# First quad of the up-projection: its sums and combinations in another order on every engine, three of its products in two pieces, and an order of its own for the copies and taps of the second quad

## The chip, the cores and the metric

The kernel runs on one core of one Trainium2 chip. A core has TensorE (PE in the profile: matrix products into PSUM, with weight loads shown as PEld), VectorE (DVE), ScalarE (ACT), GpSimd (POOL) and SyncE (SP, which here only issues DMAs), each with its own instruction queue, worked off in order; they meet through semaphores. The metric is device time in microseconds, the median over several executions.

## The reference, cut to what matters

```python
for l in range(DEPTH):                      # DEPTH = 2, D_MODEL = 1024, SEQ = 512, D_FF = 2816
    ...                                     # mixer: p = rmsnorm(x) @ w_in, two head groups, mixed
    x = x + mixed @ w_out[l]
    h = _rmsnorm(x, g_ffn[l])
    z = _dwconv_centred(h @ w_up[l], conv_w[l], conv_b[l])   # three taps along the sequence
    z_gate, z_val = jnp.split(z, [D_FF], axis=-1)
    x = x + (jax.nn.silu(z_gate) * z_val) @ w_down[l]
return _rmsnorm(x, g_final)
```

All in float32. The change lies where `mixed @ w_out` ends and `h @ w_up` begins, once in each of the two layers.

## The kernel before, in words

Everything is kept transposed: a tile of x is 128 channels by 512 tokens, and x has eight, 0 to 7. The kernel splits each matmul operand in a high part, rounded to the type fp32r, and a low part, the rest, and each product is three matmuls: high by high, high by low, low by high. For weights ACT makes the high part (`split_hi`, `high`, L717 and L970) and POOL the low part (`low`, L591), one slab of 128x1024 at a time; four slots (`w_hi`, `w_lo`) are used in turn, so a slab can be split only when the product that used its slot is done. For x ACT makes `xg_hi` (`gain_hi`, L726, with the gain of the norm multiplied in) and DVE `xg_lo` (`gain_lo`, L1187). ACT squares the tile (L730), DVE adds the squares up (`add_square`, L1198).

The output projection makes its tiles m = 0 to 7 on PE (three 128x512 matmuls per block at L1655 to L1657), in the order 0 and 1, 2, 3, 4 and 5, 6, 7. DVE adds each into x (`add_to_x`, L1424).

The up-projection runs in quads: two output tiles of the gate and two of the value half, by Strassen's method in Winograd's form, seven products in place of eight. With the channel tiles in pairs k = 0 to 3 (tiles 2k and 2k+1) and the tokens in halves, the moving operands are four blocks of x, of which three are used alone (b11, b21, b22), and four combinations T1 to T4; the weights are `A11`, `A12`, `A22` and the sums `S1` to `S4`. A product (`product`, L1941 to L1944) runs over the four pairs, each pair six matmuls of 128x256, 24 in all. The sums S1 to S4 are made by DMAs that add into SBUF, issued by POOL (`add_s1` to `add_s4`, L625 to L650). T1 to T4 are made once in a layer, pair by pair: ACT scales the two tiles (`scale_pair`, L952), POOL combines them in four instructions (`combine`, L611 to L616), ACT makes the high parts (`t_high`, L959 and L961), DVE the low parts (`t_low`, L1430 and L1434). `combine(k)` works in the buffers that `t_low(k - 1)` reads, so it waits for that.

The first quad of a layer has an order of its own (`FIRST_ORDER`: A11, A12, S4, S1, S2, A22, S3), since T1 to T4 are not there yet; between A12 and S4 PE spreads the sum of squares over the partitions (L1704), which waits for all eight tiles. All orders are written out by hand, engine by engine. Before the change, per tile m: DVE adds it into x, makes its low part, adds its square, and behind tiles 3, 4 and 6 makes T's low parts of pairs 0, 1 and 2. On PE the product A11 waits until seven tiles have their low part, A12 for all eight; S1 and S2 wait pair by pair, and A22 follows when the first result is added up (`first_c11`). Behind its products each quad is copied (ACT, `copy`, L1035), added up and scaled by DVE into four PSUM banks (`add_c11` and the others, `scale`), and convolved: ACT the middle tap (`centre`, L1021) and silu (L1026), DVE the outer taps (`taps`, L1503), gate and low part. While quad q is multiplied, ACT and DVE convolve quad q - 1 (`quad_step`). In the second quad the product S2 waits for the copies of S1 and A11 (`has_copied(2)`), which stand in ACT's queue among the convolution of the first quad.

SP loads the weights, each load behind the low part that frees its buffer; the load for S2 of the second quad waits for T's last low parts (`load_first_part`).

Of the kernel before, what the change touches and what calls it, by code (L numbers as in the profile page):

```python
# [30 lines left out]
D, S, DEPTH = 1024, 512, 2  # L31
# [102 lines left out]
def encoder(nc, xT, slabs, rank_w, gate_w, gate_b, spatial_w, spatial_b, ln_gb, gains, gla_gain, conv, consts, outT):  # L134
    with ExitStack() as ctx:
# [432 lines left out]
        def _(pool):  # L568
# [103 lines left out]
            for L in range(DEPTH):  # L672
# [7 lines left out]
                add_s2(L, 0)  # L680
                low(L, N_OUT + 7, raw(3))
                combine(L, 1)
# [7 lines left out]
                low_of_quad(L, 0, S1_)  # L690
                combine(L, 3)
                low_of_quad(L, 0, S2_)
# [20 lines left out]
        def _(act):  # L713
# [91 lines left out]
            with act.Fori(0, DEPTH) as L:  # L805
# [157 lines left out]

                def out_tile(m):
                    emit(m, m, L * 2 + 1, (x_done, L * NX + m + (1 + RING)), False, ffn_sq, S if m % 2 else H)
# [109 lines left out]

                def last_step(d):
# [28 lines left out]
                for m in range(RING):  # L1105
# [30 lines left out]
                high_a12(1)  # L1136
                copy(0, S3_, 1, p1_copy)
                for d in range(LAST + 1):
                    if d > 0:
                        first_highs(d)  # L1140
                    for q in PART_QUADS[d]:
                        if q:
                            quad_step(d, q)
# [38 lines left out]
        def _(dve):  # L1182
# [49 lines left out]
            with dve.Fori(0, DEPTH) as L:  # L1232
# [282 lines left out]
                def convolve(q):  # L1515

                    if q:
                        add_c12(q)
                        scale(q, 0)
                    taps(q, 1)  # L1520
                    if q:
                        scale(q, 2)
# [7 lines left out]
                    quad_low(q, 1)  # L1530

# [15 lines left out]
                def quad_step(d, q):  # L1547
                    if q > PART_QUADS[d][0]:
                        convolve(q - 1)
# [8 lines left out]
                for m in range(KT):  # L1558
                    add_to_x(L * NU + (N_OUT + m), m, m % RING)
                    gain_lo(m, L * 2 + 1, S if m % 2 else H)  # L1560
                    add_square(m, L * 2 + 1, m % 2, ffn_sq)
                    if m in (3, 4, 6):
                        t_low(m // 2 - 1 if m > 3 else 0)
# [87 lines left out]
        def _(pe):  # L1651
# [59 lines left out]
            for L in range(DEPTH):  # L1711
# [219 lines left out]
                def product(bank, unit, moving, first, ready=None, lead=0):  # L1931

                    slab_wait(unit)
                    for k in range(KP):
                        if ready is not None:
                            pe.wait_ge(ready, lead + k + 1)
# [9 lines left out]
                    last.then_inc(acc_ready, counted(unit))  # L1946
# [13 lines left out]
                def first_products():  # L1960
# [3 lines left out]

                    tile_added(5)
# [8 lines left out]
                    product(3, unit_of(0, S1_), t1, True, t1_ready, L * KP)  # L1974
                    pe.wait_ge(copied, L * QUADS * COPIES + 1)
                    product(1, unit_of(0, S2_), t2, False, t_ready, L * KP)
                    pe.wait_ge(c11_added, L * QUADS + 1)
                    product(0, unit_of(0, A22_), t4, True)
# [183 lines left out]
```

## Time and profile before

| | us |
|---|---|
| median of 3 runs (1094.24 to 1096.06) | 1094.91 |
| the profiled execution | 1096.63 |
| its span, first to last instruction | 1094.8 |
| PE busy in it | 1068.6 |
| mean granted TensorE clock | 0.990 of full speed |

The profiled execution is 1.83 us longer than its span and 1.72 us longer than the median. A view of the trace names an instruction by its line, its engine, what it writes and reads, and how long its engine stood idle before it and for whom. PEclk is the TensorE clock that was granted, 1.00 for 2.4 GHz and 0.50 for 1.2 GHz.

### The profile page before, as it was taken

To read this page: it belongs to the slowest core of one execution; us is meant where nothing else is said; L and a number is where in the kernel's file an instruction comes from. 1 tells how busy PE (TensorE), PEld (TensorE's weight loads), DVE (VectorE), ACT (ScalarE), POOL (GpSimd) and SP (SyncE) were. 2 spreads that over 40 slices of the span, in tenths; PEclk is the share of its full clock that TensorE was granted. 3 is DMA by queue.
4 is the path that set the end of the run, shared out by engine and by line. 5 is a ranking of instruction groups with operands and counts; after the bars stand their busy time and mean duration, and the time that the engine had idled before them with its cause. 6 is when DMAs were issued, how large, how long until landed. Compare 5 with 4: busy or idle time off the path is not lost.

```text
span 1094.8 us, 19163 instructions
## 1 busy us (share of the span) xinstructions
PE 1068.6 (98%) x6924; PEld 962.2 (88%) x6924; DVE 612.1 (56%) x922; ACT 589.9 (54%) x828; POOL 722.7 (66%) x388
## 2 busy tenths in 40 slices
PE   9999999899999999999999999979999999999997
PEld 7788887899899989998878888869989998899986
DVE  5726757657345731676636368566661676136654
ACT  7835445566366633675548344456753674257641
POOL 5334237887899957995534332669869995789940
PEclk9999999899999999999999999999999999999999
DMA  8332245587689657972522222647659976689502
GB/s 303 94 96 78 61 145 141 161 182 205 177 207 238 180 167 165 212 172 95 179 82 79 82 73 78 181 107 200 173 151 252 225 176 192 154 193 227 159 20 78
DMA packets 49779, 168.08 MB, mean 154 GB/s; under 512 B 5776, under 2 KB 8592, under 8 KB 49680
## 3 DMA queue, kind: packets, MB, share of 16 engines
q1 hardware_dynamic: 36304, 119.61, 35.0%
q0 software_dynamic: 12672, 46.14, 22.9%
q8 instruction: 55, 0.90, 0.3%
q10 hardware_dynamic: 704, 1.07, 0.3%
q14 instruction: 44, 0.36, 0.1%
HBM read 141.64 MB, written 2.10 MB: 131 GB/s over the span
## 4 chain that ended last, share of the span: by engine, by line
PE 91%; DVE 4%; ACT 2%; issue 2%; POOL 1%; DMA 1%; SPq 0%; DVEq 0%; ACTq 0%
PE acc L1941 14%; PE acc L1944 14%; PE acc L1943 14%; PE acc L1655 12%; PE acc L1656 12%; PE acc L1657 12%; PE acc L1782 3%; PE acc L1784 3%; PE acc L1783 3%; DVE arena L1503 1%; PE sides L1752 1%; PE sides L1870 1%; PE sides L1854 1%; DMA x<-xT 1%; PE sides L1860 1%
## 5 line engine op out<-in xcount | busy, mean ns | idle before, releaser
L591 POOL TENSOR_TENSOR w_lo<-w_raw,w_hi 128x1024 fp32r<-128x1024 f32 x108 | 277.9, 2644 | 50.5 <-ACT w_hi L970 34.5
L601 POOL TENSOR_TENSOR w_lo<-w_raw,w_hi 128x1024 fp32r<-128x1024 f32 x52 | 125.2, 2414 | 202.6 <-ACT w_hi L717 202.6
L1941 PE MATMUL acc<-xg_hi,w_hi 128*128 128x256 f32 x688 | 198.1, 288 | 12.4 <-DVE xg_lo L1187 7.8
L1943 PE MATMUL acc<-xg_lo,w_hi 128*128 128x256 f32 x688 | 196.7, 286 | 0.0
L1944 PE MATMUL acc<-xg_hi,w_lo 128*128 128x256 f32 x688 | 196.7, 286 | 0.0
L1655 PE MATMUL acc<-feat_hi,w_hi 128*128 128x512 f32 (+1 forms) x484 | 185.3, 383 | 1.0 <-DVE feat_lo L1439 1.0
L1656 PE MATMUL acc<-feat_lo,w_hi 128*128 128x512 f32 (+1 forms) x484 | 185.0, 382 | 0.0
L1657 PE MATMUL acc<-feat_hi,w_lo 128*128 128x512 f32 (+1 forms) x484 | 184.9, 382 | 0.0
L1941 PE MATMUL acc<-t_hi,w_hi 128*128 128x256 f32 x528 | 151.0, 286 | 4.1 <-ACT arena L1035 4.1
L1944 PE MATMUL acc<-t_hi,w_lo 128*128 128x256 f32 x528 | 150.8, 286 | 0.0
L1943 PE MATMUL acc<-t_lo,w_hi 128*128 128x256 f32 x528 | 150.8, 286 | 0.0
L1941 PEld LDWEIGHTS acc<-xg_hi,w_hi 128*128 128x128 f32 x688 | 134.2, 195 | 14.4 <-DVE xg_lo L1187 8.2
L1503 DVE SCALAR_TENSOR_TENSOR arena<-sides,conv_sb,arena 128x511 f32<-128x511 f32 x176 | 131.3, 746 | 17.7 <-DVE arena L1503 4.4
L1943 PEld LDWEIGHTS acc<-xg_lo,w_hi 128*128 128x128 f32 x688 | 134.3, 195 | 0.6 <-issue 0.5
L1944 PEld LDWEIGHTS acc<-xg_hi,w_lo 128*128 128x128 f32 x688 | 134.2, 195 | 0.0
L591 POOL TENSOR_TENSOR w_lo<-arena,w_hi 128x1024 fp32r<-128x1024 f32 x44 | 115.4, 2630 | 19.5 <-ACT w_hi L970 19.5
L717 ACT ACTIVATE w_hi<-w_raw 128x1024 fp32r<-128x1024 f32 x62 | 66.2, 1071 | 111.7 <-PE acc L1657 75.8
L970 ACT ACTIVATE w_hi<-w_raw 128x1024 fp32r<-128x1024 f32 x100 | 104.8, 1054 | 35.0 <-PE acc L1944 19.3
L1655 PEld LDWEIGHTS acc<-feat_hi,w_hi 128*128 128x128 f32 x484 | 91.0, 188 | 19.2 <-DVE feat_lo L1439 1.8
L1941 PEld LDWEIGHTS acc<-t_hi,w_hi 128*128 128x128 f32 x528 | 102.8, 195 | 4.5 <-ACT arena L1035 4.5
L1657 PEld LDWEIGHTS acc<-feat_hi,w_lo 128*128 128x128 f32 x484 | 91.0, 188 | 17.8
L1656 PEld LDWEIGHTS acc<-feat_lo,w_hi 128*128 128x128 f32 x484 | 91.0, 188 | 17.4
(194 smaller groups left out, 2155.5 us busy)
## 6 DMA issues: line engine op xcount, KB each, us to landing
w_raw<-slabs SPq DMA_DIRECT2D x144, 512.0 KB, 4.3
arena<-slabs SPq DMA_DIRECT2D x32, 512.0 KB, 4.4
mixer_sb<-slabs SPq DMA_DIRECT2D x26, 512.0 KB, 5.4
arena<-slabs POOLq DMA_DIRECT2D x24, 512.0 KB, 6.2
w_raw<-slabs POOLq DMA_DIRECT2D x20, 512.0 KB, 7.0
second_s<-slabs SPq DMA_DIRECT2D x12, 512.0 KB, 5.4
second_s<-arena POOLq DMA_DIRECT2D x12, 512.0 KB, 7.9
mixer_sb<-w_raw POOLq DMA_DIRECT2D x10, 512.0 KB, 8.3
```

Source lines behind the costliest of these rows:

```text
L591: pool.tensor_tensor(lo, source, hi.bitcast(F32), ALU.subtract).then_inc(lo_done, counted(unit))
L601: pool.tensor_tensor(w_lo[:, w], w_raw[:, w], w_hi[:, w].bitcast(F32), ALU.subtract).then_inc(lo_done, 1)
L717: act.activation(w_hi[:, w], w_raw[:, w], ACT.Copy).then_inc(hi_done, 1)
L970: act.activation(weights(unit)[0], source, ACT.Copy).then_inc(hi_done, counted(unit))
L1503: dve.scalar_tensor_tensor(out=to, in0=of, scalar=conv_sb[:, bass.ds(coef + tap, 1)], in1=to, op0=ALU.mult, op1=ALU.add).then_inc(tapped[j ...
L1655: pe.matmul(out, wh, ah, start=first, stop=False)
L1656: pe.matmul(out, wh, al, start=False, stop=False)
L1657: return pe.matmul(out, wl, ah, start=False, stop=last)
L1782: pe.matmul(acc[t][:, :], ah, wh, start=(k == 0), stop=False)
L1941: pe.matmul(out, wh, xh, start=(first and k == 0 and r == 0), stop=False, skip_group_check=True)
L1943: pe.matmul(out, wh, xl, start=False, stop=False, skip_group_check=True)
L1944: last = pe.matmul(out, wl, xh, start=False, stop=(k == KP - 1), skip_group_check=True)
```

## The change

On DVE, the low parts of T for pair 0 move from behind tile 3 to behind tile 2, those of pair 1 from behind tile 4 to ahead of it, and those of pair 2 from behind tile 6 to behind tile 7; tiles 4 and 5 are both added into x ahead of their low parts and squares. ACT makes T's high parts of pair 1 ahead of the slab A11, makes the high parts of tiles 4 to 7 apart from their squares (`out_gain`, `out_square`), and has the slab S2 ahead of `scale_pair(3)`. POOL combines pair 1 ahead of the low part of the slab for tile 7 and pair 3 behind the slab S2. On PE, A11 and A12 wait pair by pair, and S1, S2 and A22 run over pairs 0 to 2 first and over pair 3 later, behind all three. In the second quad ACT has its own order (`second_step`) and DVE too (`first_convolve`).

```diff
@@ POOL
                 add_s2(L, 0)
+                combine(L, 1)
                 low(L, N_OUT + 7, raw(3))
-                combine(L, 1)
...
                 low_of_quad(L, 0, S1_)
+                low_of_quad(L, 0, S2_)
                 combine(L, 3)
-                low_of_quad(L, 0, S2_)
@@ ACT
+                t_high(1)
                 high_a11(0)
-                out_tile(4)
-                t_high(1)
+                out_gain(4)
                 high_a12(0)
-                out_tile(5)
+                out_gain(5)
                 scale_pair(2)
-                out_tile(6)
+                out_square(4)
+                out_square(5)
+                out_gain(6)
                 high_s4(0)
+                out_square(6)
                 t_high(2)
-                out_tile(7)
                 high_s1(0)
+                out_gain(7)
+                out_square(7)
+                high_s2(0)
                 scale_pair(3)
                 copy(0, A11_, 1, u3_copy)
-                high_s2(0)
...
+                centre(0, 0)
                 copy(0, S3_, 1, p1_copy)
+                centre(0, 2)
+                second_step()
...
+                def second_step():
+
+                    high_s2(1)
+                    centre(0, 1)
+                    copy(1, S1_, bank_of(1)[0], p5_copy)
+                    high_a22(1)
+                    silu(0, 0)
+                    copy(1, A11_, 1, p1_copy)
+                    centre(0, 3)
...
@@ DVE
+                def first_convolve():
+
+                    taps(0, 0)
+                    taps(0, 1)
+                    scale(0, 3)
+                    gate(0, 0)
...
-                for m in range(KT):
+                def out_add(m):
                     add_to_x(L * NU + (N_OUT + m), m, m % RING)
...
+                for m in range(RING):
+                    out_add(m)
+                    out_low(m)
+                    out_square(m)
+                    if m == 2:
+                        t_low(0)
+                t_low(1)
+                out_add(4)
+                out_add(5)
...
+                out_add(7)
+                out_low(7)
+                out_square(7)
+                t_low(2)
@@ PE
-                    pe.wait_ge(xg_ready, L * 16 + KT + 7)
-                    product(1, unit_of(0, A11_), b11, True)
-                    pe.wait_ge(xg_ready, L * 16 + KT + 8)
-                    product(0, unit_of(0, A12_), b21, True)
+                    product(1, unit_of(0, A11_), b11, True, ready=token_tile(0))
+                    product(0, unit_of(0, A12_), b21, True, ready=token_tile(1))
...
-                    product(3, unit_of(0, S1_), t1, True, t1_ready, L * KP)
+                    product(3, unit_of(0, S1_), t1, True, early, t1_pair)
...
-                    product(0, unit_of(0, A22_), t4, True)
+                    product(0, unit_of(0, A22_), t4, True, early)
+                    product(3, unit_of(0, S1_), t1, False, late, t1_pair)
+                    product(1, unit_of(0, S2_), t2, False, late, t_pair)
+                    product(0, unit_of(0, A22_), t4, False, late)
```

DVE, from the addition of tile 6 into x (its accumulator is acc2) to the addition of tile 7 (acc3), before. `xg_lo<-x` is a tile's low part, `sides<-sides,arena` the adding of a square, `xg_lo<-mixer_sb` and `t_lo<-arena` are T's low parts of pair 2:

```order
L1424 TENSOR_TENSOR x<-x,acc2 128x512 [waits acc_ready]
L1186 REGISTER_ALU
L1187 ISA [waits xg_hi_done]
L1187 SCALAR_TENSOR_TENSOR xg_lo<-x,gains_sb,xg_hi 128x256
L1198 TENSOR_TENSOR sides<-sides,arena 128x512 [waits ssq_added,sq_done]
L1430 TENSOR_TENSOR xg_lo<-mixer_sb,xg_hi 128x256 [waits t1_hi_done]
L1434 SCALAR_TENSOR_TENSOR t_lo<-arena,t_hi 128x768 [waits t_hi_done]
L1423 REGISTER_ALU
L1424 TENSOR_TENSOR x<-x,acc3 128x512 [waits acc_ready]
```

The same stretch and what follows it, after:

```order
L1461 TENSOR_TENSOR x<-x,acc2 128x512 [waits acc_ready]
L1223 REGISTER_ALU
L1224 ISA [waits xg_hi_done]
L1224 SCALAR_TENSOR_TENSOR xg_lo<-x,gains_sb,xg_hi 128x256
L1235 TENSOR_TENSOR sides<-sides,arena 128x512 [waits ssq_added,sq_done]
L1460 REGISTER_ALU
L1461 TENSOR_TENSOR x<-x,acc3 128x512 [waits acc_ready]
L1223 REGISTER_ALU
L1224 ISA [waits xg_hi_done]
L1224 SCALAR_TENSOR_TENSOR xg_lo<-x,gains_sb,xg_hi 128x512
L1235 TENSOR_TENSOR ssq<-sides,arena 128x512 [waits ssq_added,sq_done]
L1467 TENSOR_TENSOR xg_lo<-mixer_sb,xg_hi 128x256 [waits t1_hi_done]
```

T's low parts of pair 2 have moved from ahead of tile 7 to behind its square.

POOL, from the low part of the slab S4 of the first quad to that of A22, before (the four lines from `mixer_sb<-arena` on are `combine(3)`; the low part from `arena` is S1, that from `second_s2` is S2):

```order
L591 TENSOR_TENSOR w_lo<-w_raw,w_hi 128x1024
L625 DMA w_raw<-slabs 128x1024
L591 TENSOR_TENSOR w_lo<-arena,w_hi 128x1024
L611 TENSOR_TENSOR mixer_sb<-arena 128x256
L613 TENSOR_TENSOR arena<-arena,mixer_sb 128x256
L615 TENSOR_TENSOR arena<-arena 128x256
L616 TENSOR_TENSOR arena<-arena 128x256
L591 TENSOR_TENSOR w_lo<-second_s2,w_hi 128x1024
```

and after:

```order
L591 TENSOR_TENSOR w_lo<-w_raw,w_hi 128x1024
L625 DMA w_raw<-slabs 128x1024
L591 TENSOR_TENSOR w_lo<-arena,w_hi 128x1024
L591 TENSOR_TENSOR w_lo<-second_s2,w_hi 128x1024
L611 TENSOR_TENSOR mixer_sb<-arena 128x256
L613 TENSOR_TENSOR arena<-arena,mixer_sb 128x256
L615 TENSOR_TENSOR arena<-arena 128x256
L616 TENSOR_TENSOR arena<-arena 128x256
```

The slab S2 has changed places with `combine(3)`; the low part of A22 is the next row in both.

ACT, in the second quad from its slab A22 (`waits acc_ready,a22_loaded`) to the copy of its product A11 (`arena<-acc1`), before. `scaled2` and `scaled3` belong to `centre(0, 2)` and `centre(0, 3)`, `tapped0` to the silu, which comes with a table load:

```order
L970 ACTIVATE w_hi<-w_raw 128x1024 [waits acc_ready,a22_loaded]
L1021 ISA [waits scaled2]
L1021 ISA
L1021 ACTIVATE arena<-sides,conv_sb 128x512
L1025 ISA
L1026 ACT_TABLE_LOAD
L1026 ACTIVATE sides<-arena 128x512 [waits tapped0]
L1021 ISA [waits scaled3]
L1021 ISA
L1021 ACTIVATE arena<-sides,conv_sb 128x512
L1034 REGISTER_ALU
L1035 ACTIVATE arena<-acc1 128x512 [waits acc_ready]
```

and after:

```order
L980 ACTIVATE w_hi<-w_raw 128x1024 [waits acc_ready,a22_loaded]
L1035 ISA
L1036 ACT_TABLE_LOAD
L1036 ACTIVATE sides<-arena 128x512 [waits tapped0]
L1044 REGISTER_ALU
L1045 ACTIVATE arena<-acc1 128x512 [waits acc_ready]
```

Both centres have left the place: `centre(0, 2)` stands further ahead, `centre(0, 3)` behind the copy. The table load and the silu are still ahead of it.

## Rows read from the trace of the kernel before

**Rows 1.** The page: busy time, share and instructions of each engine.
```profile
PE 1068.6 (98%) x6924; PEld 962.2 (88%) x6924; DVE 612.1 (56%) x922; ACT 589.9 (54%) x828; POOL 722.7 (66%) x388
```

**Rows 2.** PE's waits, whole span: line, releaser, us in total, times, longest.
```profile
PE acc L1941 <- DVE xg_lo L1187: 7.8, 2, 3.9
PE acc L1941 <- issue: 4.6, 2, 2.3
PE acc L1941 <- ACT arena L1035: 4.1, 2, 2.1
```

**Rows 3.** Timeline of PE, first layer: start us, us, engine, line, [idle before <-releaser].
```profile
189.38 0.39 PE L1657 MATMUL acc<-feat_hi,w_lo 128*128 128x512 f32 x1
192.06 0.36 PE L1941 MATMUL acc<-xg_hi,w_hi 128*128 128x256 f32 x1 [2.30 <-issue]
...
194.89 0.28 PE L1944 MATMUL acc<-xg_hi,w_lo 128*128 128x256 f32 x1
199.06 0.58 PE L1941 MATMUL acc<-xg_hi,w_hi 128*128 128x256 f32 x1 [3.89 <-DVE xg_lo L1187]
...
228.52 0.28 PE L1944 MATMUL acc<-xg_hi,w_lo 128*128 128x256 f32 x1
230.86 0.38 PE L1941 MATMUL acc<-t_hi,w_hi 128*128 128x256 f32 x1 [2.07 <-ACT arena L1035]
```

**Rows 4.** Stretches, both layers: busy us (x) of each engine, PEclk, DMA.
```profile
199.10:205.10 6.00, 6.00 (x25) 5.58 (x26) 0.80 (x2) 3.65 (x6) 5.27 (x6) 0.50 0.56 128
232.50:235.80 3.30, 3.30 (x18) 3.30 (x17) 1.30 (x2) 1.86 (x4) 3.30 (x2) 0.50 0.94 250
735.60:741.40 5.80, 5.36 (x25) 5.36 (x26) 0.99 (x2) 3.62 (x6) 4.58 (x5) 0.53 0.60 141
```

**Rows 5.** Timeline of DVE, first layer: start us, us, line, operands, idle before.
```profile
168.05 0.69 DVE L1424 TENSOR_TENSOR x<-x,acc 128x512 f32<-128x512 f32 x1 [0.43 <-PE acc L1657]
170.18 3.61 DVE L1187 SCALAR_TENSOR_TENSOR xg_lo<-x,gains_sb,xg_hi 128x512 fp32r<-128x512 f32 x1 [1.45 <-ACT xg_hi L726]
...
188.46 0.75 DVE L1187 SCALAR_TENSOR_TENSOR xg_lo<-x,gains_sb,xg_hi 128x512 fp32r<-128x512 f32 x1 [1.06 <-ACT xg_hi L726]
...
196.52 0.67 DVE L1424 TENSOR_TENSOR x<-x,acc 128x512 f32<-128x512 f32 x1
```

**Rows 6.** Timeline of POOL, first layer, same columns.
```profile
167.57 2.42 POOL L591 TENSOR_TENSOR w_lo<-w_raw,w_hi 128x1024 fp32r<-128x1024 f32 x1
169.92 0.87 POOL L632 DMA_DIRECT2D second_s<-arena  x1
170.53 2.70 POOL L591 TENSOR_TENSOR w_lo<-w_raw,w_hi 128x1024 fp32r<-128x1024 f32 x1
...
190.15 0.72 POOL L611 TENSOR_TENSOR mixer_sb<-arena 128x256 f32<-128x256 f32 x1 [4.51 <-ACT arena L952]
...
193.21 2.57 POOL L591 TENSOR_TENSOR w_lo<-w_raw,w_hi 128x1024 fp32r<-128x1024 f32 x1
...
199.68 2.37 POOL L591 TENSOR_TENSOR w_lo<-arena,w_hi 128x1024 fp32r<-128x1024 f32 x1 [3.08 <-ACT w_hi L970]
...
215.94 1.20 POOL L625 DMA_DIRECT2D arena<-slabs  x1
216.55 3.03 POOL L591 TENSOR_TENSOR w_lo<-w_raw,w_hi 128x1024 fp32r<-128x1024 f32 x1
```

**Rows 7.** Timeline of ACT, first layer, same columns.
```profile
170.48 1.32 ACT L952 ACTIVATE arena<-x,gains_sb 128x512 f32<-128x512 f32 x2
...
227.73 1.28 ACT L1026 ACT_TABLE_LOAD   x1
...
230.23 0.58 ACT L1035 ACTIVATE arena<-acc 128x512 f32<-128x512 f32 x1
```

**Rows 8.** Line L632 (POOL), the one sum issued at 212.97: issue and landing.
```profile
L632 POOL DMA_DIRECT2D mixer_sb<-w_raw x1: 884/884/884, 213.0 to 213.0; - x1
...
DMA to landing us min/median/max: 8.8/8.8/8.8
```

More of the change, by code:

```diff
@@ L962, in t_high, with out_gain, out_square @@
                                    scale=-1.0).then_inc(t_hi_done, 1)
+                def out_gain(m):
+                    act.wait_ge(x_done, L * NX + m + (1 + RING))
+                    on_its_own(act)
+                    gain_hi(m, L * 2 + 1, S if m % 2 else H)
+                def out_square(m):
+                    act.wait_ge(ssq_added, (L * 2 + 1) * KT + m - 1)
+                    on_its_own(act)
+                    square(m, L * 2 + 1, m % 2, ffn_sq)
                 def out_tile(m):
@@ L1074, in quad_step @@
                         high_down(d, 2)
+                def second_step():
[6 more added lines that the diff above has]
+                    centre(0, 3)
+                    high_s3(1)
+                    high_s4(1)
+                    feat_high(0, 0)
+                    silu(0, 1)
+                    copy(1, S2_, 1, u2_copy)
+                    high_s1(2)
+                    feat_high(0, 1)
+                    high_a11(2)
+                    copy(1, S3_, 1, u3_copy)
+                    high_a12(2)
                 def last_step(d):
@@ L1530, in convolve @@
                     quad_low(q, 1)
+                def first_convolve():
[3 more added lines that the diff above has]
+                    gate(0, 0)
+                    taps(0, 2)
+                    quad_low(0, 0)
+                    taps(0, 3)
+                    gate(0, 1)
+                    quad_low(0, 1)
                 def convolve_last(q):
@@ L1929, in _, with product @@
                             project(j, feat)
-                def product(bank, unit, moving, first, ready=None, lead=0):
+                def product(bank, unit, moving, first, pairs=range(KP), ready=None):
                     slab_wait(unit)
-                    for k in range(KP):
+                    for k in pairs:
                         if ready is not None:
-                            pe.wait_ge(ready, lead + k + 1)
+                            pe.wait_ge(*ready(k))
                         for r in range(2):
@@ L1945, in product @@
                                              skip_group_check=True)
-                    last.then_inc(acc_ready, counted(unit))
+                    if pairs[-1] == KP - 1:
+                        last.then_inc(acc_ready, counted(unit))
                 def tokens(odd, half):
@@ L1963, in tile_added, with token_tile, t1_pair, t_pair @@
                         pe.wait_ge(x_done, L * NX + RING + m + 1)
+                    def token_tile(odd):
+                        return lambda k: (xg_ready, L * 16 + KT + (2 * k + odd + 1))
+                    def t1_pair(k):
+                        return t1_ready, L * KP + (k + 1)
+                    def t_pair(k):
+                        return t_ready, L * KP + (k + 1)
+                    early, late = range(KP - 1), range(KP - 1, KP)
                     tile_added(5)
-                    pe.wait_ge(xg_ready, L * 16 + KT + 7)
-                    product(1, unit_of(0, A11_), b11, True)
-                    pe.wait_ge(xg_ready, L * 16 + KT + 8)
-                    product(0, unit_of(0, A12_), b21, True)
+                    product(1, unit_of(0, A11_), b11, True, ready=token_tile(0))
+                    product(0, unit_of(0, A12_), b21, True, ready=token_tile(1))
                     pe.wait_ge(o_gated, L * 4 + 2)
```

27 lines of the change are left out of this document (17 added, 10 removed).

## The prediction, made blind

> **What bounds the kernel now.** I began with the busy times: PE is busy for 1068.6 us of the span of 1094.8 [rows 1], so PE sets the time, and a change can only give back what PE waits or runs slowly. PE's waits come next [rows 2]: three places, each met once in each layer, 3.9, 2.3 and 2.05 us. The timeline places them [rows 3]. The first is ahead of A11 of the first quad (192.06), the second ahead of A12 (199.06, for the low part of tile 7), the third ahead of S2 of the second quad (230.86, for a copy by ACT). Between first and last matmul of A11 lie 23 steps in 2.83 us, so a matmul of 128x256 costs 0.12 us, a pair 0.72, a product 2.88; a 128x512 costs twice a step, 0.24. From start to start the three waits are then 2.45, 4.05 and 2.2 us, 8.7 in a layer. The stretches show what follows [rows 4]: from 199.1 to 205.1, behind the second wait, the granted clock is 0.50, and again from 232.5 to 235.8, behind the third; the second layer shows 0.53 in the stretch at 735.6. Half of that time is lost, 3.0 and 1.7 us, 4.7 in a layer. So the first quad and what hangs on it cost 13.4 us in each layer, 26.8 in all: nothing more can be won here.
>
> Why the second wait: tile 7's matmuls were issued by 189.38 [rows 3], yet DVE added the tile into x only at 196.52 [rows 5]. It stood in its own queue, behind T's low parts.
>
> **The change part by part.** No matmul, weight slab, DMA or elementwise operation is added or removed; all of it is order and waits. I work on the time axis of the first layer, with PE free at 189.6 as before, since nothing ahead of that on PE moves.
>
> *Waits of A11 and A12 by pairs.* A11 starts at once, at 189.6: its pairs 0 to 2 need tiles 0, 2 and 4. A12's last pair asks for the low part of tile 7 at 189.6 + 7 x 0.72 = 194.7. The first wait is gone (2.45 saved), if tiles 4 to 6 are in time.
>
> *DVE's order.* T's low parts of pair 0 now stand ahead of the addition of tile 3. They need T's high part, which ACT has by 168.5, and by then POOL is at a low part of its own, 167.57 to 169.99 [rows 6]. Here the rows matter most: a DVE operation with two operands in SBUF does not run beside POOL's. The low part of a tile takes 0.75 us when POOL is quiet (188.46) and took 3.61 at 170.18, where it ended 0.56 us after POOL's [rows 5, 6]. So tile 3 is added at about 170.8 in place of 168.05. PE doesn't need that tile yet; ACT's high part, square and `scale_pair(1)` follow it, and `scale_pair(1)` ends at about 170.8 + 0.7 + 0.2 + 0.6 + 0.5 + 1.3 = 174.1 in place of 171.8 [rows 7]. Then T's low parts of pair 1 and the additions of tiles 4 and 5 follow at about 180 to 182, each with one more collision. Tile 6 comes at about 188 and tile 7 at 192 (196.5 before). ACT makes tile 7's high part behind `t_high(2)` and the slab S1, by about 194.0. DVE then needs 0.75 us, but POOL has just issued a DMA and starts the low part of S1 at the same time. This is the position of 170.18: POOL's DMA issue at 169.92, DVE's start at 170.18, POOL's low part at 170.53 [rows 5, 6]. I take the same outcome: DVE is held until 196.4 and the low part is there at 197.2, a wait of 2.5 us ahead of A12's last pair. If DVE gets through, there is none.
>
> The Trainium skill ("SBUF — State Buffer", section "Who interferes with whom") says of this lock that whichever instruction issues first holds it to its end. The rows differ: at 170.18 DVE started 0.35 us ahead of POOL's operation and ended after it. By the rule the low part of tile 7 would go first; what that gives is the first rival.
>
> *POOL's order.* `combine(1)` now stands ahead of tile 7's slab and waits for `scale_pair(1)`: 174.1. From there to the low part of A22 POOL has three combinations at 3.06 (190.15 to 193.21 [rows 6]), 9.2; seven low parts at 2.42, 16.9; three DMA issues at 1.2 (issue and low part together take 3.64 at 215.94 to 219.58, so the issue 1.2), 3.6. Sum 29.7: A22 is ready at 203.8 at the earliest. Before, POOL had 4.51 and 3.08 us to spare here [rows 6]; now there is none. DVE's operations get in between, and `combine(3)` waits for T's low parts of pair 2, which stand behind tile 7: I put 2.4 on that, so 206.2. PE asks for A22 at 189.6 + 5.76 (A11, A12) + 0.4 (the spread) + 2.88 (S4) + 4.32 (three pairs each of S1 and S2) = 203.0. The two waits (A12's last pair and A22) are not added: whichever comes, PE reaches A22 at 203.8 to 206.2, 0.8 to 3.2 us late. I take 3.2, since both the DVE collision and the POOL chain lead there.
>
> *The pieces.* S1's last pair needs T of pair 3, and comes now 6.5 us later than in one piece; this hides `combine(3)` and `t_low(3)`. The price: S3 needs the copy of S2, and on ACT the slab S1 of the second quad (1.0) and the copy of S1 (0.5) stand ahead of that copy (0.6), all behind S1's last piece; PE has only 1.44 us of last pieces for these 2.1. A new wait of 0.7.
>
> *The second quad.* ACT's copy of A11 stood behind two centres, a table load of 1.28 and a silu, and came at 230.23 [rows 7]; with one centre behind it and one moved ahead, it comes before PE asks for it. That takes the third wait away (2.2). What is late next is POOL: a low part with a DMA issue ahead takes 3.64, PE's product 2.88, and such an issue stands ahead of A11, A12, S2 and A22 of this quad. Counted from the end of S1's last piece, which frees the slot, the low part of the new S1 is there at 1.05 + 2.5 = 3.6 and A22's at 3.6 + 4 x 3.64 = 18.2; PE asks for S1 at 1.44 + 0.7 + 2.88 = 5.0 and for A22 at 5.0 + 4 x 2.88 = 16.5. So 1.6 us of new waits, in short ones ahead of A12, S2 and A22. Bounds: 0, if POOL is early, and 3, if it has nothing in hand (4 x 0.76).
>
> *The clock.* Both half-clock stretches came behind waits [rows 3, 4], the second behind a single one of 2.2 us. New waits are 3.2 + 0.7 + 1.6 = 5.5 us, in pieces, within some 35 us. I take one stretch like the shorter one, 1.7 us; ends: none, and both as before, 4.7.
>
> **Sum.** Per layer 13.4 - 5.5 - 1.7 = 6.2, for two layers 12.4. Span 1094.8 - 12.4 = 1082.4; the profiled execution 1096.6 - 12.4 = 1084.2, and as the median lies 1.7 lower, 1082.5. With the kinder and the harsher ends of the terms (new waits 4 to 6.5, clock 1.7 to 3.4) this case runs from 1077.5 to 1088.
>
> **Rivals.**
> *DVE goes first.* If DVE's short operations pass ahead of POOL's where they issue first, A12 doesn't wait and A22 waits 1.6: new waits 3.9, none above 1.6, and the clock stays. 13.4 - 3.9 = 9.5 per layer: 1075.9. For it: at 192 the queues are close. Against it: 170.18.
> *The waits only move.* DVE loses a collision at tile 5 or 6 as well, PE's wait ahead of A12 nears 4 us again with POOL's wait on top: 7 us of waits, and both half-clock stretches (4.7): 1.7 saved per layer, 1091.5.
> *Given back later.* PE comes to the second and third quad 6 us earlier, but their weights may not: the DMA share was 0.94 at 232.5 [rows 4]. All of it back: 1094.9. Against it: the share was 0.56 from 199 to 205, so there is room ahead.
> *Slower: ACT behind the sum S2.* In the second quad ACT now makes the slab S2 ahead of the centre and of two copies that PE waits for. That slab waits for a DMA sum, issued at 212.97 and landed 8.8 us later, at 221.8 [rows 8]. If it comes a microsecond later than that, at 222.8, then slab (1.0), centre (0.8), copy of S1 (0.5), slab A22 (1.0), table load and silu (1.8) and the copy of A11 (0.6) end at 228.5, and S2 waits 5 us where I have 0.7; with both half-clock stretches the layer has 5.5 + 4.3 + 4.7 = 14.5 in place of 13.4: 2.2 us slower in all, 1097.1. It decides from a landing at about 222.5. Against it: with POOL's chain ahead by 3 us the sum is issued near 210.
> That the edit doesn't take effect is not a case: the order is written out by hand.
>
> **How the numbers follow.** A measurement of this kernel can tell about 0.2%, 2.2 us. Forecast 0.55 (1077.5 to 1088); DVE first 0.20; waits move 0.14, of which 0.03 lies within 2.2 us of no change; given back 0.05; slower 0.06. Faster 0.55 + 0.20 + 0.11 = 0.86, same 0.08, slower 0.06. The range 1071 to 1091.5 leaves out the last two cases, the top of the third (0.04) and the tail of the second (0.03).
>
> **What would show it.** A11 must start within 0.3 us of tile 7's last matmul. A wait ahead of A12's last pair for `xg_lo`, or ahead of A22 for POOL's `w_lo`, shows the lock and the chain; a wait of 0.7 ahead of S3 for a copy, and short waits for `w_lo` in the second quad, the rest; the copy of A11 must no longer release PE. The stretches must show at most one half-clock piece of some 3.4 us per layer. I am wrong if PE's waits in the first quad stay above 6 us per layer, if the clock falls twice, or if PE waits in the third quad or later.

## The result, and the profile after

Five executions of the changed kernel on the chip gave a median of 1089.5 us (1089.23 to 1090.92), five of the kernel before, on the same chip, 1095.24. The ratio is 0.9949, with a 95% interval from 0.9935 to 0.9964: faster by 5.7 us, beyond the 0.2% that can be told from no change. The forecast was 1082.5, a gain of 12.4. The profiled executions differ by 7.1 us in their spans (1094.8 and 1087.7).

The page of the changed kernel, the row that answers to [rows 1], and PE's waits over the whole span (line, releaser, us in total, times, longest), which answer to [rows 2]:

```profile
PE 1064.4 (98%) x6924; PEld 956.8 (88%) x6924; DVE 613.1 (56%) x922; ACT 589.9 (54%) x828; POOL 721.4 (66%) x388
```
```profile
PE acc L2013 <- DVE xg_lo L1224: 10.9, 2, 5.5
PE acc L2013 <- ACT arena L1045: 1.4, 2, 0.7
...
PE acc L2013 <- POOL w_lo L591: 1.0, 4, 0.3
```

The wait for `issue` (4.6) is gone, and that for ACT has shrunk from 4.1 to 1.4. But the wait for `xg_lo`, the low part of a tile by DVE, has grown from 7.8 to 10.9. The timeline of PE in the first layer, in the columns of [rows 3], shows where:

```profile
189.74 0.39 PE L1729 MATMUL acc<-feat_hi,w_lo 128*128 128x512 f32 x1
189.97 0.28 PE L2013 MATMUL acc<-xg_hi,w_hi 128*128 128x256 f32 x1
...
194.88 0.28 PE L2016 MATMUL acc<-xg_hi,w_lo 128*128 128x256 f32 x1
200.62 0.58 PE L2013 MATMUL acc<-xg_hi,w_hi 128*128 128x256 f32 x1 [5.46 <-DVE xg_lo L1224]
...
215.46 0.28 PE L2016 MATMUL acc<-t_hi,w_lo 128*128 128x256 f32 x1
216.43 0.39 PE L2013 MATMUL acc<-t_hi,w_hi 128*128 128x256 f32 x1 [0.68 <-ACT arena L1045]
...
228.53 0.35 PE L2013 MATMUL acc<-t_hi,w_hi 128*128 128x256 f32 x1 [0.33 <-POOL w_lo L591]
...
231.81 0.36 PE L2013 MATMUL acc<-t_hi,w_hi 128*128 128x256 f32 x1 [0.19 <-POOL w_lo L591]
...
274.29 0.50 PE L1727 MATMUL acc<-feat_hi,w_hi 128*128 128x512 f32 x1 [0.49 <-DVE feat_lo L1476]
```

A11 starts right behind tile 7's last matmul. A12's last pair, however, waits from 194.88 to 200.62 for tile 7's low part: two waits have become one, nearly as long. S3 waits 0.68 us, the second quad has two short waits for POOL, and the wait of 2.07 for a copy in the second quad is gone. From tile 7's last matmul to the first matmul of the down product are 84.55 us (189.74 to 274.29); before, from 189.38 to the same matmul at 277.73, 88.35. So the first layer gains 3.8 us; between the same marks of the second layer it is 3.6 (87.78 before, 84.18 after). The stretches (columns as in [rows 4]) show the clock:

```profile
200.62:204.43 3.81, 3.81 (x12) 2.78 (x13) 3.05 (x5) 1.39 (x2) 1.76 (x3) 0.50 0.11 23
733.40:737.00 3.60, 3.23 (x9) 2.20 (x10) 2.94 (x6) 1.39 (x2) 1.26 (x2) 0.53 0.23 44
233.00:236.00 3.00, 3.00 (x28) 3.00 (x27) 2.21 (x4) 1.92 (x3) 3.00 (x3) 1.00 1.00 296
```

One stretch at the lower level (0.50, 1.2 GHz) is left in each layer, behind the long wait; that in the second quad [rows 4] is at 1.00 now.

Why is tile 7's low part late? The timelines of DVE and POOL (columns as in [rows 5, 6]):

```profile
184.05 4.31 DVE L1224 SCALAR_TENSOR_TENSOR xg_lo<-x,gains_sb,xg_hi 128x512 fp32r<-128x512 f32 x1 [0.28 <-ACT xg_hi L726]
...
193.18 0.68 DVE L1461 TENSOR_TENSOR x<-x,acc 128x512 f32<-128x512 f32 x1
195.27 5.30 DVE L1224 SCALAR_TENSOR_TENSOR xg_lo<-x,gains_sb,xg_hi 128x512 fp32r<-128x512 f32 x1 [1.42 <-ACT xg_hi L726]
```
```profile
183.78 0.89 POOL L637 DMA_DIRECT2D arena<-slabs  x1 [0.30 <-POOL w_lo L591]
184.38 2.73 POOL L591 TENSOR_TENSOR w_lo<-mixer_sb,w_hi 128x1024 fp32r<-128x1024 f32 x1
186.75 1.05 POOL L611 TENSOR_TENSOR mixer_sb<-arena 128x256 f32<-128x256 f32 x1
187.88 1.08 POOL L613 TENSOR_TENSOR arena<-arena,mixer_sb 128x256 f32<-128x256 f32 x1
...
194.45 0.88 POOL L625 DMA_DIRECT2D w_raw<-slabs  x1
195.06 2.66 POOL L591 TENSOR_TENSOR w_lo<-arena,w_hi 128x1024 fp32r<-128x1024 f32 x1
197.38 2.63 POOL L591 TENSOR_TENSOR w_lo<-second_s,w_hi 128x1024 fp32r<-128x1024 f32 x1
```

Tile 7 was added at 193.18 (196.52 before), and its low part was issued at 195.27 and took 5.30 us, where it takes 0.75 alone. It ended at 200.57, half a microsecond behind the second of two low parts of POOL, those of the slabs S1 (from 195.06) and S2 (from 197.38, ended 200.01). Tile 5's low part, at 184.05, was held in the same way through the low part of A12 and the first instruction of `combine(2)` (to 187.80), and ended at 188.36, within the row of the second. The forecast had DVE lose to one operation of POOL; here it lost to two, twice. The experiments ask why.

### The profile page after: what moved, and what is told of

Same layout as the page of the kernel before. It is cut to its first block, busy times and chain, and to the rows that moved or that the text cites. A ratio compares the mean times of both kernels' runs of the same rounds, so it can differ in the third digit from the quotient of the medians.

```text
span 1087.7 us, 19165 instructions
## 1 busy us (share of the span) xinstructions
PE 1064.4 (98%) x6924; PEld 956.8 (88%) x6924; DVE 613.1 (56%) x922; ACT 589.9 (54%) x828; POOL 721.4 (66%) x388
## 4 chain that ended last, share of the span: by engine, by line
PE 84%; DVE 4%; POOL 4%; issue 4%; ACT 3%; DMA 1%; SPq 0%; DVEq 0%; ACTq 0%; POOLq 0%
PE acc L2013 12%; PE acc L2016 12%; PE acc L2015 12%; PE acc L1727 11%; PE acc L1728 11%; PE acc L1729 11%; PE acc L1854 3%; PE acc L1856 3%; PE acc L1855 3%; POOL w_lo L591 2%; DVE arena L1540 1%; DVE xg_lo L1224 1%; PE sides L1824 1%; PE sides L1942 1%; PE sides L1926 1%
## 5 line engine op out<-in xcount | busy, mean ns | idle before, releaser
L2013 PE MATMUL acc<-xg_hi,w_hi 128*128 128x256 f32 x688 | 197.2, 287 | 10.9 <-DVE xg_lo L1224 10.9
```

The source lines that it names most:

```text
L2013: pe.matmul(out, wh, xh, start=(first and k == 0 and r == 0), stop=False, skip_group_check=True)
```

## The experiments

The kernel before was measured beside each kernel on the same chip. Its medians there run from 1094.67 to 1095.91 us, so times of kernels from different experiments compare to about a microsecond.

### Which part of the change brought the gain

*The second quad's orders alone*, on the kernel before: `second_step` on ACT and `first_convolve` on DVE, first quad as before.

```diff
+                centre(0, 0)
                 copy(0, S3_, 1, p1_copy)
+                centre(0, 2)
+                second_step()
...
+                    if q == 1:
+                        first_convolve()
```

> The kernel before with the second quad's own order on ACT and DVE alone; the first quad is as before. The wait ahead of S2 of the second quad (2.2 us from start to start) and the half clock behind it (1.7) go, and at most 1.6 us of short waits for POOL's low parts come: 2.3 to 3.9 per layer, time 1087.5 to 1090.5. If this is right, nearly all that the change gains comes from its second quad and its first quad gains next to nothing. Rival: the second quad's order does nothing without the first quad's earlier sums, and the time stays within 2 us of 1095.

Measured 1088.19 us; the kernel before beside it 1095.91; ratio 0.9929 (0.9912 to 0.9945). This is within the first range: 7.7 us, at least as much as the whole change gains (the two intervals overlap, so that it is more is not shown). Its waits on PE:

```profile
PE acc L1978 <- DVE xg_lo L1210: 6.7, 2, 3.9
PE acc L1978 <- issue: 4.6, 2, 2.3
```

The two old waits of the first quad stand as before, but for 1.15 us less ahead of A12 in the second layer, where A11 itself ran at a granted clock of 0.52 (726.60 to 728.80). In the second quad nothing is left, not even for POOL.

*The first quad's part alone*: the changed kernel with `second_step`, `first_convolve` and the moved centres taken out.

> The changed kernel with the second quad on ACT and DVE as before: the change's first quad alone. From the waits of the changed kernel (5.6 ahead of A12 and 0.85 ahead of S3 from start to start, and 1.9 of half clock, where before had 6.5 and 3.0) it should save about 1.2 per layer, 1093.5. From the difference between the changed kernel and the second quad's order alone (1.3 the other way) it should save nothing or cost up to 2: 1095 to 1098. The forecast's own terms for this part (6.5 + 3.0 - 3.9 = 5.6 per layer) give 1085.

Measured 1094.44, before 1095.61; ratio 0.9986 (0.9977 to 0.9996). A gain of 1.2 us in two layers, between the two figures that I gave: half of what was counted from the waits, and a tenth of what the forecast's terms give. So the miss lies in the first quad. The two gains add up to 8.9, and the change has 5.7. The waits for POOL in the second quad (0.33 and 0.19 us idle in a layer, 1.6 from start to start in two layers), which neither part alone shows, are half of the difference. The wait ahead of S3 is no part of it, since the first quad's part alone waits 0.68 there too. Some of the rest may be a clock stretch that both parts gained: in the first layer of the first quad's part alone the wait of 2.06 ahead of S2 of the second quad stands, but the clock behind it is 1.00 (231.20 to 236.00), where before had 0.50.

### Is it POOL that holds DVE, and what does the hold cost

*POOL's order undone at one place* of the changed kernel: `combine(3)` ahead of the slab S2, as before.

```diff
                 low_of_quad(L, 0, S1_)
-                low_of_quad(L, 0, S2_)
                 combine(L, 3)
+                low_of_quad(L, 0, S2_)
```

> The changed kernel with one part undone: on POOL the combination of pair 3 stands again ahead of the low part of the slab S2 in the first quad. Theory A (DVE's low part of tile 7 is held as long as POOL has its next operation ready, here two low parts of 2.4 us each one behind the other): the combination waits for DVE, so POOL stands still behind the low part of S1, the low part of tile 7 comes some 2.4 us earlier, PE's wait ahead of the last pair of A12 falls from 5.5 to about 3.0 us, and about 1 us of that comes back as a wait ahead of S2 or A22, since the slab S2 is later. Time 1086 to 1088. Rival C (tile 7 is late by its own queue, POOL does not matter): the wait stays at 5.4 and the time at 1089.5 or above.

Measured 1085.48, before 1095.91; ratio 0.9905 (0.9889 to 0.9922), 4 us faster than the changed kernel and half a microsecond below the range. PE's wait for DVE:

```profile
PE acc L2013 <- DVE xg_lo L1224: 6.3, 2, 3.2
```

`combine(3)` waits for DVE, so POOL has nothing to run behind S1, and tile 7's low part, issued at 194.74, took 2.99 us and ended 0.55 behind S1's. Theory A holds; with POOL's next operation gone, DVE loses one operation, though the DMA issue still stands ahead of it.

*Tile 7 first*: the changed kernel with ACT's high part of tile 7 ahead of `t_high(2)` and the slab S1.

```diff
+                out_gain(7)
                 t_high(2)
                 high_s1(0)
-                out_gain(7)
                 out_square(7)
```

> The changed kernel with ACT's high part of tile 7 ahead of T's high parts of pair 2 and of the slab S1. It then comes at about 194.6, POOL can begin the low part of S1 only at about 196.7, and DVE's low part of tile 7 finds POOL at no operation of its own but the DMA issue: theory A says that it takes 0.75 us, PE's wait ahead of A12's last pair falls from 5.5 to about 0.6, and since all slabs on POOL come 1.7 us later, PE waits about 3.3 ahead of A22 or S2: time 1085 to 1087. Rival C (tile 7 is late for another reason): A12's wait stays above 2.

Measured 1084.76, before 1095.91; ratio 0.9897 (0.988 to 0.9913). DVE's row for tile 7, and the two waits of PE that came in exchange:

```profile
195.03 0.75 DVE L1224 SCALAR_TENSOR_TENSOR xg_lo<-x,gains_sb,xg_hi 128x512 fp32r<-128x512 f32 x1 [1.07 <-ACT xg_hi L726]
```
```profile
198.28 1.10 PE L1776 MATMUL sides<-ssq,ones_r 128*128 128x512 f32 x2 [1.46 <-DVE ssq L1235]
...
208.43 0.35 PE L2013 MATMUL acc<-t_hi,w_hi 128*128 128x256 f32 x1 [1.87 <-POOL w_lo L591]
```

Issued within a DMA issue of POOL (194.54 to 195.43), with no operation of POOL behind it until 196.98, the low part took 0.75 us. So tile 7 is not late by itself, and a DMA issue by itself does not hold DVE. The wait for A12 fell to 0.6; in the first layer 3.3 us of others came, as expected in size, though nearly half of it ahead of the spread, which I had not named. The time is a little below the range.

### When does DVE lose to two operations

Two low parts of POOL one behind the other do not always hold DVE through both. In the kernel before, DVE's rows 205.98 and 207.61 meet three of them:

```profile
205.98 1.70 DVE L1430 TENSOR_TENSOR xg_lo<-mixer_sb,xg_hi 128x256 fp32r<-128x256 f32 x1 [0.48 <-ACT xg_hi L959]
207.61 3.16 DVE L1434 SCALAR_TENSOR_TENSOR t_lo<-arena,t_hi 128x768 fp32r<-128x768 f32 x1
```
```profile
205.00 2.40 POOL L591 TENSOR_TENSOR w_lo<-second_s,w_hi 128x1024 fp32r<-128x1024 f32 x1
207.35 2.60 POOL L591 TENSOR_TENSOR w_lo<-w_raw,w_hi 128x1024 fp32r<-128x1024 f32 x1
209.90 3.13 POOL L591 TENSOR_TENSOR w_lo<-arena,w_hi 128x1024 fp32r<-128x1024 f32 x1
```

The first ended at 207.68, within the second low part's row, the second at 210.77, within the third's: each got its turn at the first border. What differs in the changed kernel is the DMA issue just ahead: here an instruction of `combine(3)` stands ahead of the first low part.

*The issue of the sum S1 moved* from ahead of the low part of S1 to behind that of S2.

```diff
-                add_s1(L, 1)
                 low_of_quad(L, 0, S1_)
                 low_of_quad(L, 0, S2_)
+                add_s1(L, 1)
```

> The changed kernel with POOL's DMA issue of the sum S1 of the second quad moved from ahead of the low part of S1 to behind that of S2. The two low parts still stand one behind the other, but begin about 0.6 us earlier, so that DVE's low part of tile 7 is issued while POOL is inside the first of them and no longer during the DMA issue between two. Theory A1 (an operation of DVE that is issued between two of POOL's loses twice; one issued inside an operation of POOL's goes at its end, as at 205.98 before): the low part of tile 7 is there at about 197.7, PE's wait ahead of A12's last pair is about 2.7 us, time about 1084. Theory A2 (as long as POOL's queue is full, DVE waits): it is there at about 200, the wait is 4.9, time about 1088.5.

Measured 1082.69, before 1095.91; ratio 0.9881 (0.9864 to 0.9897), nearly 7 us faster than the changed kernel. DVE and POOL:

```profile
194.90 2.24 DVE L1224 SCALAR_TENSOR_TENSOR xg_lo<-x,gains_sb,xg_hi 128x512 fp32r<-128x512 f32 x1 [1.42 <-ACT xg_hi L726]
```
```profile
194.24 2.36 POOL L591 TENSOR_TENSOR w_lo<-arena,w_hi 128x1024 fp32r<-128x1024 f32 x1
196.55 2.83 POOL L591 TENSOR_TENSOR w_lo<-second_s,w_hi 128x1024 fp32r<-128x1024 f32 x1
```

The low part ended at 197.14, half a microsecond behind the first of the two, and PE's wait was 2.4 us. Theory A2 (DVE waits while POOL's queue is full) falls. But two things were changed at once: the issue, and where in POOL's operation DVE came.

*The square first*: POOL is left alone, and DVE comes later, since ACT squares tile 7 before it makes its high part.

```diff
+                act.wait_ge(x_done, L * NX + 7 + (1 + RING))
+                out_square(7)
                 out_gain(7)
-                out_square(7)
```

> The changed kernel with ACT's square of tile 7 ahead of its high part, and nothing else: POOL's order and its DMA issue stay where they are. DVE's low part of tile 7 is then issued 0.6 us later, at about 195.9, when POOL is inside the low part of S1. Theory A1 (issued inside an operation of POOL's it goes at that operation's end; issued between two it loses both): it is finished at about 198.1, 2.5 us earlier than in the changed kernel though it is issued later, PE's wait ahead of A12's last pair falls from 5.5 to about 3.0, time about 1085.5. Theory A2 (while POOL has its next operation ready, DVE waits): the low part is finished at 200.6 as before, the wait stays at 5.5, time 1089.5.

Measured 1090.37, before 1095.61; ratio 0.9955 (0.9938 to 0.9971), the same as the changed kernel, and PE's wait for `xg_lo` is 10.9 again. Theory A1 (what counts is whether DVE is issued inside an operation of POOL or between two) falls too:

```profile
195.57 4.77 DVE L1225 SCALAR_TENSOR_TENSOR xg_lo<-x,gains_sb,xg_hi 128x512 fp32r<-128x512 f32 x1 [1.93 <-ACT xg_hi L726]
```
```profile
194.22 0.89 POOL L625 DMA_DIRECT2D w_raw<-slabs  x1
194.83 2.66 POOL L591 TENSOR_TENSOR w_lo<-arena,w_hi 128x1024 fp32r<-128x1024 f32 x1
197.15 2.63 POOL L591 TENSOR_TENSOR w_lo<-second_s,w_hi 128x1024 fp32r<-128x1024 f32 x1
```

DVE came 0.74 us into S1's row, 0.46 behind the end of the issue, and still lost both. So it is not where DVE comes that decides. Two theories were left: A3, that it is the DMA issue directly ahead of the first operation, and A5, that it is how long the second has been ready. ACT's slab S2 was finished 0.8 us before the border in the changed kernel and in this one, and 0.3 with the issue moved.

*Both issues moved*: that of S1 as above, and that of the first quad's S3, which stood ahead of the low part of A12.

```diff
-                add_s3(L, 0)
                 low_of_quad(L, 0, A12_)
                 combine(L, 2)
+                add_s3(L, 0)
```

> The kernel with the sum S1's issue moved (1082.7), and also the DMA issue of the sum S3 of the first quad moved from ahead of the low part of A12 to behind the combination of pair 2. DVE's low part of tile 5, which took 4.3 us from 183.7 because it was issued in that DMA issue, is then issued inside the low part of A12. Theory A1: it is finished at about 186.6 in place of 188.0, tiles 6 and 7 are added 1.4 us earlier, PE's wait ahead of A12's last pair falls from 2.4 to about 1.3, and of that a part comes back ahead of A22, which has POOL's chain in front: time 1080 to 1082.5. Theory A2: tile 5's low part still takes over 4 us and nothing moves.

Measured 1078.31, before 1095.61; ratio 0.9841 (0.9825 to 0.9858), below the range that I gave. Tile 5's low part and POOL's operations around it, and PE's waits for DVE:

```profile
184.22 2.51 DVE L1224 SCALAR_TENSOR_TENSOR xg_lo<-x,gains_sb,xg_hi 128x512 fp32r<-128x512 f32 x1 [0.30 <-ACT xg_hi L726]
```
```profile
183.55 2.63 POOL L591 TENSOR_TENSOR w_lo<-mixer_sb,w_hi 128x1024 fp32r<-128x1024 f32 x1
186.13 1.20 POOL L611 TENSOR_TENSOR mixer_sb<-arena 128x256 f32<-128x256 f32 x1
```
```profile
PE acc L2013 <- DVE xg_lo L1224: 1.4, 2, 0.7
```

Tile 5's low part takes 2.51 in place of 4.31 and ends at 186.73, at the first border, though `combine(2)` stands ready behind it as before. Everything behind it comes earlier, PE's waits for `xg_lo` are 0.7 each, and A22 comes no more than 0.25 us late for POOL.

*Another issue at the old place*: as both moved, but the issue of S3 directly ahead of the low part of S1.

```diff
                 combine(L, 2)
-                add_s3(L, 0)
                 low_of_quad(L, 0, S4_)
+                add_s3(L, 0)
                 low_of_quad(L, 0, S1_)
```

> The kernel with both DMA issues moved (1078.3), with the issue of the first quad's sum S3, harmless behind the combination of pair 2, moved on to directly ahead of the low part of S1. Theory A3 (an operation of POOL that follows directly on a DMA issue is followed by the next one without a gap, so DVE loses both; elsewhere DVE goes at the end of the first, wherever it was issued): the low part of tile 7, issued at about 193.7, is finished at about 198.8 in place of 195.9, PE's wait ahead of A12's last pair is 3.7 in place of 0.7, time 1084.5 to 1086. If it was something particular to the sum S1's issue, the low part is finished by 196.6, the wait is 1.3 and the time 1079.5.

*The slab S2 early*: as both moved, with ACT's slab S2 ahead of the square of tile 7.

```diff
+                high_s2(0)
                 out_square(7)
-                high_s2(0)
```

> The kernel with both DMA issues moved (1078.3), with ACT's slab S2 ahead of its square of tile 7. POOL's low part of S2 could then start 1.0 us before that of S1 ends, as in the changed kernel (0.8), where it was 0.4 with the issues moved. Theory A3 (the DMA issue directly ahead decides): nothing moves, tile 7's low part is finished at about 195.9, the wait stays at 0.7, time 1078 to 1079. Theory A5 (DVE goes between two operations of POOL only if the second has become ready late): the low part is held through S2, the wait is about 3, time 1083.

The first measured 1087.06 (before 1094.67; ratio 0.9931, 0.9916 to 0.9946), the second 1077.69 (ratio 0.9844, 0.9829 to 0.9859), a little below its range. DVE and POOL with the other issue, then DVE, POOL and ACT's slab S2 with that slab early:

```profile
193.12 5.32 DVE L1224 SCALAR_TENSOR_TENSOR xg_lo<-x,gains_sb,xg_hi 128x512 fp32r<-128x512 f32 x1 [1.42 <-ACT xg_hi L726]
```
```profile
192.30 0.87 POOL L637 DMA_DIRECT2D arena<-slabs  x1
192.91 2.68 POOL L591 TENSOR_TENSOR w_lo<-arena,w_hi 128x1024 fp32r<-128x1024 f32 x1
195.27 2.62 POOL L591 TENSOR_TENSOR w_lo<-second_s,w_hi 128x1024 fp32r<-128x1024 f32 x1
```
```profile
192.95 2.29 DVE L1224 SCALAR_TENSOR_TENSOR xg_lo<-x,gains_sb,xg_hi 128x512 fp32r<-128x512 f32 x1 [1.41 <-ACT xg_hi L726]
```
```profile
192.29 2.41 POOL L591 TENSOR_TENSOR w_lo<-arena,w_hi 128x1024 fp32r<-128x1024 f32 x1
194.65 2.83 POOL L591 TENSOR_TENSOR w_lo<-second_s,w_hi 128x1024 fp32r<-128x1024 f32 x1
```
```profile
192.73 1.04 ACT L980 ACTIVATE w_hi<-second_s 128x1024 fp32r<-128x1024 f32 x1
```

With another DMA issue in the same place the low part is held through both again (5.32 us), and PE's wait is 3.8. With S2 ready 0.9 us ahead of the border (ACT ended it at 193.77) and no issue there, DVE goes at the first border (2.29). A3 held both times, A5 fell. The time with the other issue came out a microsecond above the range: both layers ran on behind the wait at a granted clock of 0.50.

### What the two pieces are worth

*One piece*: the kernel with S1's issue moved, and the products S1, S2 and A22 over all four pairs at once, as before the change.

```diff
-                    product(3, unit_of(0, S1_), t1, True, early, t1_pair)
+                    product(3, unit_of(0, S1_), t1, True, ready=t1_pair)
...
-                    product(3, unit_of(0, S1_), t1, False, late, t1_pair)
-                    product(1, unit_of(0, S2_), t2, False, late, t_pair)
-                    product(0, unit_of(0, A22_), t4, False, late)
```

> The kernel with the sum S1's issue moved (1082.7), and the products S1, S2 and A22 of the first quad in one piece each, as before the change. S2 is then finished 0.7 us and a product earlier, so ACT copies it before PE asks for S3, and the wait of 0.7 ahead of S3 goes: 1081.3, if T's low parts of pair 3 are there in time (needed at about 204.7, there at 202.5; the other three at 207.6, there at 207.0). Rival (the pieces hide pair 3): PE waits a microsecond or more for pair 3 ahead of S1's or S2's last pair, and the time is 1083 or above.

Measured 1081.47, before 1095.61; ratio 0.9871 (0.9854 to 0.9887), 1.2 us below the kernel in two pieces, as expected: the wait ahead of S3 is gone and pair 3 was in time. But the waits and the stretch behind A12's wait in the first layer tell another story than the sum:

```profile
PE acc L2013 <- POOL w_lo L591: 2.4, 6, 0.5
```
```profile
197.70:201.00 3.30, 3.24 (x22) 2.76 (x23) 3.30 (x4) 1.85 (x3) 3.07 (x2) 1.00 0.07 25
```

POOL's waits are 1.2 us longer than with two pieces (1.2 there), which takes most of S3's 1.4 back, and the stretch ran at 1.00 where the other kernel had 0.54 (shown below); that alone is worth about 1.5. In the second layer, where both ran at 1.00, the marks lie 80.38 us apart in one piece and 80.47 in two. So the gain is not shown to be that of the pieces.

*One piece with both issues moved*:

> Both DMA issues moved and the products S1, S2 and A22 in one piece each. The wait of 0.7 ahead of S3 goes as it did in the kernel with one issue moved (1.2 for two layers there), if pair 3 is in time: PE needs T's low parts of S1 at about 203.4 (there at 201.3) and those of S2 at 206.3 (there at 205.8). Time 1077. Rival: pair 3 comes late now that the rest is earlier, PE waits 0.5 to 1 ahead of S2's last pair, time 1078 to 1079.

Measured 1077.92, before 1094.67; ratio 0.9846 (0.9833 to 0.9859). No wait for pair 3 came, yet the time is that of the two pieces (1078.31, and 1077.69 with S2 early): what S3 no longer waits, PE waits for POOL's low parts in the second quad, where POOL's steps of 3.6 us against PE's 2.88 are now the limit. Either form beats both kernels, by 17 us the one before and by some 11 the changed one.

## Why the prediction was right or wrong

*A11.* Right: it starts at 189.97, no wait.

*A12's last pair.* This is the step that failed. PE asked for it at 195.0, as forecast (194.7), and the collision was where I put it, at the DMA issue ahead of S1's low part. But I let DVE lose to one operation, as at 170.18 [rows 5, 6], and there POOL had nothing ready behind that one: the row could not show what a second would do. The change put a second behind it, by moving S2's slab ahead of `combine(3)`. The wait was 5.6 us from start to start, and I had 2.5, or 3.2 for whichever of A12 and A22 came last. This term alone is 2.4 us per layer, 4.8 of the 5.3 by which the spans' difference (7.1) stays behind the forecast (12.4). Where POOL had nothing ready behind S1's low part (`combine(3)` ahead of S2), the wait was 3.3 from start to start. So 2.3 of the 5.6 are the second operation's; for one operation 2.5 was somewhat low.

*DVE's order.* Wrong in the same way: "each with one more collision" was two for tile 5 (184.05), so tiles 6 and 7 were added at 189.68 and 193.18, not at 188 and 192. The rival in which the waits only move named this collision, and its 7 us of waits per layer nearly came (5.6, 0.85, and 0.5 and 0.35 for the short ones, from start to start). That is in part luck: it put 4 us ahead of A12 with POOL's wait on top, where A12 alone waited 5.6 and A22 not at all, and it kept both half-clock stretches, of which one went. So its 1091.5 lies above the measured time. By my own test I was wrong: the waits in the first quad, 5.6 and 0.85, are above 6 us.

*The Trainium skill's rule* ("SBUF — State Buffer", section "Who interferes with whom"), by which the one that issues first holds the ports to its end, again does not agree with the rows as they stand: at 184.05 DVE was issued 0.3 us ahead of the row of POOL's low part and ended behind the operation after it. But this row and that of 170.18 both stand behind a DMA issue, whose own row overlaps that of the low part by 0.3 us (184.38 to 184.67), so which of the two was first is not beyond doubt. The rival built on the rule, 1075.9, did not happen.

*POOL's chain.* A22's low part was there at 207.99, not by 206.2, since `combine(3)` stood until 202.51 waiting for DVE, which was held itself. PE, over five microseconds late by then, did not have to wait for it. With both issues moved the chain came earlier too (204.97), and A22 waited 0.25.

*The pieces.* Right in the wait: 0.7 forecast, 0.68 idle, 0.85 from start to start. What they hide is not shown: with one issue moved and with both, no wait for pair 3 came without them, and undoing them gained 1.2 us beside a change of the clock in one kernel and nothing in the other; the changed kernel itself was not run in one piece. One figure of this part is off, though no sum rests on it: S1's last pair comes six pairs later than in one piece, 4.3 us, not 6.5.

*The second quad.* Right in kind, and better in size: the copy releases PE no more, and the short waits were 0.33 and 0.19 (0.84 from start to start) where I had 1.6. The count of four steps of 3.64 each was too dear for POOL: in the first and the last the issue followed the low part at once, and they took 2.94 and 2.95 (215.49 to 218.43, 225.67 to 228.62); the two between took 3.62.

*The clock.* One stretch per layer, as forecast: 3.81 us at 0.50 in the first, 1.9 lost, and 1.6 in the second, for 1.7.

*Given back later and ACT behind the sum S2.* Neither came: PE waits 0.5 ahead of the down product, as before, and nowhere in the third quad.

*The rest.* Measured terms give 4.2 us for the first layer, the marks 3.8; some 0.4 there is in no term. The kinder end of the range does not follow from its own terms: new waits of 4 and a clock of 1.7 leave 7.7 per layer, 1079.5 and not 1077.5. The result lies past the other end, 1088.

## What to carry to other kernels

When a row shows an operation held once, ask what stood ready behind the holder: an engine order that puts a second ready operation there, behind a DMA issue, took the hold from 2.99 to 5.30 us here, with no instruction added. On two engines that get in each other's way, look where the DMA issues stand, not only at the operations; moving two issues by a few places was worth 11 us here, twice what the change gained. And measure the parts of a change apart: one part alone gained as much as the whole change here, and the whole hid that the other gave 1.2 us.

## What the runs showed of the hardware that I had not expected

In every row read around the first quad, a low part by POOL with a DMA issue directly ahead was followed by POOL's next operation, where that stood ready, without a turn for DVE; without an issue directly ahead, DVE's operation with two operands in SBUF got its turn at the first border. Held through two: 4.31 and 5.30 us (changed kernel), 4.77 (square first), 5.32 (other issue). Held through one, with the second ready: 1.70 and 3.16 (before), 2.24, 2.51 and 2.29. The rows behind an issue also read otherwise: S1's row of 2.66 from 195.06 reaches 0.34 us into the next one's, where without an issue, 194.24 and 2.36, it reaches 0.05 into it. Why an issue has this effect is not settled; no run looked inside it. A third operation did not go ahead in the one place where such an operation stood ready: in the changed kernel the second instruction of `combine(2)` followed the first at 187.88, and DVE's operation ended at 188.36, 0.56 us behind the end of that first one, while the second took 1.08 us, where that of `combine(1)`, at 175.55, took 0.74.

The clock did not follow the length of a wait alone. Behind 2.42 and 2.43 us in the two layers of the kernel with one issue moved, the same matmuls ran at 0.54 and at 1.00:

```profile
197.20:200.40 3.20, 3.20 (x10) 2.25 (x11) 3.20 (x3) 1.80 (x3) 3.00 (x2) 0.54 0.06 23
726.90:730.00 3.10, 3.04 (x20) 2.56 (x21) 3.10 (x4) 1.86 (x3) 3.08 (x2) 1.00 0.03 8
```

So a term for the clock behind a wait of that size can only be given as a range, from nothing to half of such a stretch.
